# Feed-forward block with shared expert rows: coefficients posted to the partner's partition and tile, look-ups masked four tiles at a time, and the pairing steps of units 1 to 3 moved

## The edit

- The second look-up goes. Before, a guest's coefficient was added into a table by expert (`post_gates`, `collect`), and the host looked it up again by expert. Now the guest works out from the found name the partner's partition (`place_p`) and its unit and pick (`place_k`); `post` multiplies the one-hot of `place_p` with the coefficients placed by `place_k`, and `gates`, now 128 by 64, holds the sum at the host's own partition and tile.
- The look-up's result is masked 4 tiles at a time on VectorE (`cut`, 128 by 512), and ScalarE adds up each tile's 128 values (`sum_up`); before, VectorE did both, tile by tile (`read_out`).
- In unit 0 a pick can now be guest to a later pick of unit 0 as well; before only to one of units 1 to 3.
- The steps of unit 1 are spread over U3 and V0, those of units 2 and 3 over V1 and V2, in both orders (VectorE's and `beside`); `mark(2)` goes from U3 to behind it.

```diff
-        gates = fixed("gates", [P, NKEY])
+        gates = fixed("gates", [P, UNITS * TOPK])
-        found = fixed("found", [P, TOPK])
+        found = fixed("found", [P, 2, TOPK])
+        posts = fixed("posts", [P, TOPK, UNITS * TOPK])
...
@@ -682,35 +682,31 @@
                         m = pe.transpose(tr[:, group % 2, P * q:P * q + P], hot_a[:, 4 * group + q, :], ident)
                     m.then_inc(first_turned, 1)
 
-            def look_up(unit, again=False):
-
-                if again:
-                    pe.wait_ge(gates_ready, unit + 1)
-                else:
-                    pe.wait_ge(table_ready, 1)
-                for group in range(4):
-                    n = n_look(unit, group, again)
+            def look_up(unit, lo=0, hi=4):
+
+                pe.wait_ge(table_ready, 1)
+                for group in range(lo, hi):
+                    n = 4 * unit + group
                     if n < 2:
                         pe.wait_ge(ln_set, 8)
                     else:
                         pe.wait_ge(look_read, n - 1)
-                    if not again:
-                        pe.wait_ge(first_t_ready, 4 * unit + group + 1)
+                    pe.wait_ge(first_t_ready, n + 1)
                     for q in range(4):
-                        m = pe.matmul(z[:, group % 2, P * q:P * q + P], hot_at[:, 4 * group + q, :],
-                                      (gates if again else table)[:, :], start=True, stop=True)
+                        m = pe.matmul(z[:, group % 2, P * q:P * q + P], hot_at[:, 4 * group + q, :], table[:, :],
+                                      start=True, stop=True)
                     m.then_inc(looked, 1)
 
-            def post_gates(unit):
-
-                pe.wait_ge(gates_weighed, unit + 1)
+            def post(unit):
+
+                pe.wait_ge(posts_ready, unit + 1)
                 if unit == 0:
                     pe.wait_ge(keys_read, UNITS - 1)
                 else:
                     pe.wait_ge(gates_ready, unit)
                 for k in range(TOPK):
-                    m = pe.matmul(yps[:, 0:NKEY], hot_a[:, k, :], claims[:, k, :], start=k == 0, stop=k == TOPK - 1)
-                m.then_inc(gated, 1)
+                    m = pe.matmul(yps[:, 0:UNITS * TOPK], hot_a[:, k, :], posts[:, k, :], start=k == 0, stop=k == TOPK - 1)
+                m.then_inc(posted, 1)
 
             for unit in range(1, UNITS):
                 unit_queries(unit)
@@ -729,14 +725,16 @@
                 claim_experts(unit)
             turn_first(0)
             look_up(0)
-            post_gates(0)
+            post(0)
             for b in range(2):
                 pe.matmul(sc[:, b, :], alpha_i[:, :], x1[:, b, :], start=True, stop=False)
             beside = {
-                (0, 3): lambda: (turn_first(1), look_up(1)), (0, 6): lambda: post_gates(1), (0, 8): lambda: look_up(1, True),
-                (0, 15): lambda: turn_first(2), (1, 0): lambda: look_up(2), (1, 2): lambda: post_gates(2),
-                (1, 4): lambda: look_up(2, True),
-                (1, 7): lambda: (turn_first(3), look_up(3)), (1, 9): lambda: post_gates(3), (1, 11): lambda: look_up(3, True),
+                (0, 2): lambda: turn_first(1), (0, 3): lambda: look_up(1, 0, 2), (0, 6): lambda: look_up(1, 2, 3),
+                (0, 7): lambda: look_up(1, 3, 4), (0, 13): lambda: post(1),
+                (1, 2): lambda: turn_first(2), (1, 3): lambda: look_up(2, 0, 2), (1, 4): lambda: look_up(2, 2, 3),
+                (1, 5): lambda: look_up(2, 3, 4), (1, 10): lambda: post(2),
+                (1, 14): lambda: turn_first(3), (1, 15): lambda: look_up(3, 0, 2), (2, 0): lambda: look_up(3, 2, 3),
+                (2, 1): lambda: look_up(3, 3, 4), (2, 6): lambda: post(3),
             }
             for unit in range(UNITS):
                 for k in range(TOPK):
@@ -889,9 +887,19 @@
                 for group in range(4):
                     act.wait_ge(first_turned, 4 * unit + group + 1)
                     if unit:
-                        act.wait_ge(looked, n_look(unit - 1, group, unit > 1) + 1)
+                        act.wait_ge(looked, 4 * unit - 3 + group)
                     act.activation(hot_at[:, 4 * group:4 * group + 4, :].rearrange("p k s -> p (k s)"), tr[:, group % 2, :],
                                    ACT.Copy).then_inc(first_t_ready, 1)
+
+            def sum_up(unit):
+
+                for group in range(4):
+                    act.wait_ge(look_cut, 4 * unit + group + 1)
+                    for q in range(4):
+                        k, c = 4 * group + q, P * q
+                        m = act.activation(z[:, group % 2, c:c + P], z[:, group % 2, c:c + P], ACT.Copy,
+                                           accum_out=found[:, unit % 2, k:k + 1])
+                    m.then_inc(look_read, 1)
 
             def table_out():
 
@@ -915,12 +923,15 @@
             table_out()
             unit_gelu(0)
             first_out(0)
+            sum_up(0)
             unit_gelu(1)
             unit_gelu(2)
             first_out(1)
-            first_out(2)
+            sum_up(1)
             unit_gelu(3)
-            first_out(3)
+            for unit in range(2, UNITS):
+                first_out(unit)
+                sum_up(unit)
             act.activation(root_warm[:, :], con[:, 0:1], ACT.Sqrt)
             norm_root(2)
 
@@ -1220,79 +1231,70 @@
                 if unit == 0:
                     dve.wait_ge(claimed, UNITS)
                 else:
-                    dve.wait_ge(first_turned, 4 * unit)
-                    dve.wait_ge(gated, unit)
+                    dve.wait_ge(posted, unit)
                 one_hot(hot_a, unit, 0).then_inc(again_ready, 1)
                 link(one_hot(hot_b, unit, 1))
 
-            def read_out(unit, dst, again=False):
-
-                for group in range(4):
-                    n = n_look(unit, group, again)
-                    dve.wait_ge(looked, n + 1)
-                    for q in range(4):
-                        k, c = 4 * group + q, P * q
-                        m = dve.scalar_tensor_tensor(out=z[:, group % 2, c:c + P], in0=z[:, group % 2, c:c + P], scalar=1.0,
-                                                     in1=hot_b[:, k, :], op0=ALU.mult, op1=ALU.mult,
-                                                     accum_out=dst[:, k:k + 1])
-                    m.then_inc(look_read, 1)
-                dve.wait_ge(look_read, n_look(unit, 3, again) + 1)
+            def cut(unit, group):
+
+                dve.wait_ge(looked, 4 * unit + group + 1)
+                bank = z[:, group % 2, :].rearrange("p (q b) -> p q b", q=4)
+                dve.tensor_tensor(bank, bank, hot_b[:, 4 * group:4 * group + 4, :], ALU.mult).then_inc(look_cut, 1)
 
             def decide(unit):
 
-                read_out(unit, found)
-                link(dve.tensor_tensor(other[:, :], found[:, :], names(unit), ALU.subtract))
+                dve.wait_ge(look_read, 4 * unit + 4)
+                link(dve.tensor_tensor(other[:, :], found[:, unit % 2, :], names(unit), ALU.subtract))
                 dve.scalar_tensor_tensor(out=eid[:, :], in0=half_id[:, unit, 0, :], scalar=float(NKEY), in1=half_id[:, unit, 1, :],
                                          op0=ALU.mult, op1=ALU.add)
                 dve.tensor_copy(other_i[:, 0, :], other[:, :])
-                if unit == 0:
-                    dve.tensor_scalar(later[:, :], other[:, :], CLAIM + TOPK * P - 0.5, None, ALU.is_gt)
-                else:
-                    dve.tensor_tensor(later[:, :], other[:, :], names(unit), ALU.is_gt)
+                dve.tensor_tensor(later[:, :], other[:, :], names(unit), ALU.is_gt)
                 link(dve.tensor_scalar(few[:, :], other[:, :], CLAIM + PICKS - 0.5, None, ALU.is_lt))
                 dve.scalar_tensor_tensor(out=paired[:, :], in0=other[:, :], scalar=CLAIM - 0.5, in1=few[:, :],
                                          op0=ALU.is_gt, op1=ALU.mult)
-                dve.tensor_scalar(other_i[:, 1, :], other_i[:, 0, :], T - 1, None, ALU.bitwise_and)
                 link(dve.tensor_tensor(guest[:, :], later[:, :], few[:, :], ALU.mult))
-                dve.tensor_copy(token[:, :], other_i[:, 1, :])
-                dve.tensor_tensor(host[:, :], paired[:, :], guest[:, :], ALU.subtract)
                 dve.scalar_tensor_tensor(out=expert_v[:, unit, :], in0=guest[:, :], scalar=float(ABSENT), in1=eid[:, :],
                                          op0=ALU.mult, op1=ALU.add).then_inc(expert_v_ready, 1)
+                dve.tensor_tensor(host[:, :], paired[:, :], guest[:, :], ALU.subtract)
+                dve.tensor_scalar(other_i[:, 1, :], other_i[:, 0, :], T - 1, None, ALU.bitwise_and)
+                dve.tensor_scalar(other_i[:, 2, :], other_i[:, 0, :], P - 1, None, ALU.bitwise_and)
+                link(dve.tensor_scalar(other_i[:, 3, :], other_i[:, 0, :], 7, None, ALU.logical_shift_right))
+                dve.tensor_copy(token[:, :], other_i[:, 1, :])
```

(99 more changed lines are left out.)

## The program it belongs to

```python
def _peer_chunk(xc, w_peer_q, sub_keys_1, sub_keys_2, expert_u, expert_v):
    q = (xc @ w_peer_q).reshape(C, PEER_HEADS, 2, HALF_KEY)
    s1 = einsum('chd,nd->chn', q[:, :, 0], sub_keys_1)
    s2 = einsum('chd,nd->chn', q[:, :, 1], sub_keys_2)
    ...
    best, pos = lax.top_k(cand, TOPK)
    eidx = take_along_axis(cidx, pos, axis=-1).reshape(C, PEER_HEADS * TOPK)
    g = softmax(best)
    h = einsum('cd,ced->ce', xc, expert_u[eidx])
    a = gelu(h) * g
    return einsum('ce,ced->cd', a, expert_v[eidx])
```

## The kernel as it stood

| what | before |
|---|---|
| median of 3 runs | 740.25 us (739.45 to 742.08) |
| the profiled execution's own time | 738.98 us |
| its span on the slowest core (core 1) | 737.2 us |
| spans of the 8 cores | 729.1 to 737.2 us |
| busy: PE, DVE, ACT, POOL | 499.1, 372.7, 65.2, 200.6 us |
| moved by DMA | 241.43 MB, mean 328 GB/s |
| last U3 product on VectorE begins | 587.7 us |
| V tiles multiplied by TensorE from 596.7 to 652.1 us | 11 |
| last V tile's products begin | 727.5 us |

### One profiled run, no edit

The page is one execution under the profiler, slowest core; times in us unless marked ns, Lnnn a source line. Parts: engine busy times, 40 slices in busy tenths (PEclk is TensorE's granted clock), DMA queues, the critical chain, the costliest instruction groups (busy, mean ns, idle before and its releaser), DMA issues. The chain is left out here.

```text
span 737.2 us, 6679 instructions; the slowest of 8 cores (729.1 to 737.2 us)
## 1 busy us (share of the span) xinstructions
PE 499.1 (68%) x2604; PEld 221.4 (30%) x2604; DVE 372.7 (51%) x854; ACT 65.2 (9%) x139; POOL 200.6 (27%) x135
## 2 busy tenths in 40 slices
PE   3899998998666766597913035043668579799974
PEld 0122333333111212255602034030444255543211
DVE  0500497411000100249789999999989757640002
ACT  0000012542000010011010001000100000100000
POOL 0000000000000000005383455668855823135400
PEclk9899999999999999897856565566879889999998
DMA  8999999999999999999999999999999999869994
GB/s 241 339 343 337 346 337 338 343 341 340 337 344 343 339 345 339 342 339 342 341 329 342 343 338 337 321 332 339 345 335 341 325 342 343 294 210 325 347 340 156
DMA packets 35221, 241.43 MB, mean 328 GB/s; under 512 B 5186, under 2 KB 5442, under 8 KB 5990
## 3 DMA queue, kind: packets, MB, share of 16 engines
q0 software_dynamic: 18432, 124.92, 49.8%
q1 hardware_dynamic: 16758, 116.09, 46.4%
HBM read 249.78 MB, written 0.52 MB: 340 GB/s over the span
## 5 line engine op out<-in xcount | busy, mean ns | idle before, releaser
L381 POOL DMA_INDIRECT ring<-exp_u,expert x64 | 111.8, 1746 | 288.0 <-DVE expert L1186 209.9
L752 PE MATMUL sc<-ring,spread 128*64 128x512 f32 x512 | 124.0, 633 | 41.7 <-DMA ring<-exp_v,expert_v 41.7
L1305 DVE SCALAR_TENSOR_TENSOR ring<-ring,x 128x2048 f32<-128x2048 f32 x64 | 143.2, 2289 | 11.4 <-DMA ring<-exp_u,expert 11.2
L385 POOL DMA_INDIRECT ring<-exp_v,expert_v x64 | 87.3, 1365 | 83.3 <-PE sc L752 69.5
L415 PE MATMUL z<-ring,xT 128*64 128x512 f32 x384 | 90.6, 602 | 19.9 <-DMA ring<-weights 19.8
L752 PEld LDWEIGHTS sc<-ring,spread 128*64 128x64 f32 x512 | 35.9, 143 | 120.9 <-issue 61.4
L668 PE MATMUL sc<-claims,hot_a 128*128 128x128 f32 x128 | 21.7, 349 | 53.8 <-DVE claims L1203 53.8
L712 PE MATMUL yps<-claims,hot_a 128*128 128x128 f32 x128 | 24.2, 376 | 33.9 <-DVE claims L1203 33.9
L415 PEld LDWEIGHTS z<-ring,xT 128*64 128x64 f32 x384 | 24.4, 136 | 72.3 <-issue 36.9
L415 PE MATMUL z<-ring,mT 128*64 128x512 f32 x128 | 31.0, 604 | 16.2 <-DMA ring<-weights 15.4
L1109 DVE BATCH_NORM_STATS2 bank_stat<-sc 128x6 f32<-128x512 f32 x2 | 1.4, 700 | 72.7 <-PE sc L752 72.6
(11 more groups left out here) (247 smaller groups left out, 528.2 us busy)
## 6 DMA issues: line engine op xcount, KB each, us to landing
ring<-weights SPq DMA_DIRECT2D x108, 1024.0 KB, 33.6
xT<-x_t SPq DMA_DIRECT2D x1, 1152.0 KB, 11.7
ring<-exp_u,expert POOLq DMA_INDIRECT x64, 24.9
ring<-exp_v,expert_v POOLq DMA_INDIRECT x64, 24.7
out<-y SPq DMA_DIRECT2D x2, 256.0 KB, 2.1
xT<-x_t SPq DMA_DIRECT2D x1, 384.0 KB, 3.7
par<-params SPq DMA_DIRECT2D x1, 272.0 KB, 14.3
con<-consts SPq DMA_DIRECT2D x1, 172.0 KB
```

The costliest lines, as they stand in the source:

```text
L381: pool.indirect_dma_start(ring[n % RING][:, :], None, exp_u, bass.IndirectOffsetOnAxis(ap=expert[:, unit, k:k + 1], axis=0)).then_inc(gath ...
L385: pool.indirect_dma_start(ring[n % RING][:, :], None, exp_v, bass.IndirectOffsetOnAxis(ap=expert_v[:, unit, k:k + 1], axis=0), bounds_chec ...
L752: m = pe.matmul(sc[T * e:T * e + T, b, :], spread[:, unit, k, :], w[:, c:c + B], start=False, stop=last)
L1305: dve.scalar_tensor_tensor(out=row, in0=row, scalar=1.0, in1=x2[:].rearrange("p c f -> p (c f)"), op0=ALU.mult, op1=ALU.mult, accum_out=hi ...
```

## Timing with the edit

Run time went down by 0.98%.

The kernel after took 732.12 us (median, 731.64 to 736.26) against 740.27 us before: a ratio of 0.9902, 95% interval 0.9883 to 0.9921. The forecast was 730.4 us with a range of 727.0 to 736.0.

What follows compares the result with a forecast made beforehand. Transfers of expert rows were taken to bound the kernel where the change acts. Closing the hole (8.4 us) and unit 0's skipped rows (1.5 us) made 9.9 us: 740.25 becomes 730.4 us, range 727.0 to 736.0.

Steps and rivals of the forecast that it cites:

- What bounds the kernel: V tiles: expert-row transfers bound it, 3.1 us a tile at 341 GB/s, against 1.73 us of TensorE's own work.
- the hole: 640 to 670 us, DMA share down to 0.44 and 0.74: 7.0 MB moved where 341 GB/s gives 10.2, 9.4 us lost.
- the work removed: Units 2 and 3: second look-ups, the 3.57 us wait for weighed claims, half the moving columns of a 5.46 us sum go.
- The cost of VectorE's `send`: VectorE's send gains a wide one-hot and costs about as much as before.
- The hole's worth, 8.4 us: 640 to 670 us: the hole closes nearly whole; of 9.4 us lost, 1 us is left standing.
- The skipped rows, 1.5 us: Guests inside unit 0 skip 76 more rows, 0.6 MB, 1.8 us on full DMA engines, of which 1.5 counted.
- The way to the other side, 743 us: Unit 1's late layout and unit 2's waits on three engines starve the ring some 12 us, not 9; slower's chance 0.04.

## Looking back

### Why the forecast of the time held, and where its terms were off

**The main cause.** The kernel gained 8.2 us (740.27 to 732.12, ratio 0.9902), most of it because the steps of units 2 and 3 no longer stand close together in front of the V tiles, so TensorE frees ring slots in time and the DMA engines do not run dry at 640 to 660 us. With the old steps merely moved to spread places the kernel took 735.4 us, 5.4 us less than the kernel before beside it (ratio 0.9926): about three quarters of the gain. With the new steps at the old places it took 745.9 us (ratio 1.0063), slower than before. The rest of the gain is the rows (0.83 MB on core 1, 0.71 MB on the mean of the cores) that unit 0 now skips: without them the kernel took 2.26 us more in runs side by side, and 2.0 us more on the mean of the cores.

**What bounds the kernel: right.** The forecast said that transfers bound it, that TensorE at 1.73 us a tile would keep ahead of 3.1 us of transfer, and that the packed steps made the hole. The DMA share in the windows at 640 and 650 us went from 0.44 and 0.74 to 0.98 and 1.00, and DMA idle time from 600 us to the last 12 us of the stream from 7.8 to 0.6 us (mean of the cores).

**What closes the hole: only half right.** The forecast credited two things together, the work removed (second look-up, the wait for the weighed claims, half of the sum's columns) and the spread places. The removed work brought no measurable time here: with spread places the old steps, second look-up and all, leave 0.8 us idle in that stretch, the new ones 0.6 us. Half of the sum's columns saved 0.05 us (3.79 against 3.84 us at the same clock). The wait in front of the sum was not removed but only hidden by the new places. At the old places the new steps make the hole larger, 13.0 us where it was 7.8, since their chain from look-up to sum passes through three engines and takes longer: 9.5 us from the end of the look-up's products to the start of the sum, where it was 7.2 us. TensorE waits 5.92 us in front of each sum, where it was 3.6 us, and then runs the sum at the lower clock, in 7.09 us where it was 5.46 us.

**The cost of VectorE's `send`: nearly right, and it speaks against the step above.** The forecast said that `send`, which prepares what the guests post, would cost about as much as before. It took 5.2 us in place of 4.6, and `decide` before it, the choice of guest and host, 2.1 in place of 1.3. With the same work in front of the sum, the wait could not go. It only matters when TensorE stands still in front of the sum: with one unit's steps spread over 16 tiles, the wait is 0 and 0.77 us.

**The hole's worth, 8.4 us: too high.** Moving the steps alone brought 5.4 us (740.73 to 735.37). The hole did close; part of the time was given back at the end. In the last 12 us of the stream the DMA engines idle 6.0 us on the mean of the cores where it was 2.6 us: they no longer finish together, and the last tile waits for the last of them. In the profiles of kernels whose hole was closed and that skipped rows, this tail was 5.7 to 6.1 us, two repeats included; in the two with a hole of 7.8 and 13.0 us it was 2.6 and 2.9 us. So 3.4 of the 7.2 us won in the hole went to the tail. The account closes on the mean of the cores: with the steps moved alone the idle time fell by 7.0 us in the hole and 0.9 us ahead of it and rose by 3.4 us in the tail, 4.5 us in all, and the mean span over all runs fell by 4.9 us (735.8 to 730.9). A single profile shows this less well: the start of the last V tile's products moved by 2.1 us only in that kernel's, since the same bytes took 2.4 us more of busy time, and two profiles of the kernel after differ as much (339.8 and 341.0 GB/s at full share). That the hole had levelled the engines, by letting the ones behind catch up 60 us ahead of the end, fits the kernels here but was not tested by itself. Uneven skipping explains it at most in part: with every row gathered the tail was still 4.4 us.

The Trainium skill, "DMA: Bandwidth & Descriptors", section "Latency and other measured facts", says that DMA engines 7 and 15 are usually slower than the others in traces and gives a cause only as a guess. The uneven tail fits this; the rows here show the mean over 16 engines, so which of them came last is open.

**The skipped rows, 1.5 us: too low.** The forecast shared the skips equally among the combinations of guest and host unit, which gave 0.6 MB for the new one, and took 0.3 us off its 1.8 us without a row for that. The new combination skipped 0.83 MB on core 1 and 0.71 MB on the mean of the cores, and the side-by-side runs put it at 2.26 us. With every row gathered the kernel took 29.1 us more for 10.14 MB (one run), so a skipped row is worth about its bytes in full, though it leaves a small packet.

**The way to the other side, 743 us: it did not come.** It needed unit 1's late layout to starve the ring of 14 buffers, and the steps of unit 2 to wait for one another on three engines. In the trace VectorE laid unit 1 out by 585.4 us, V unit 1's first tile was multiplied at 590.7 us, and the DMA share from 560 to 640 us was 0.98 to 1.01 in windows of 10 us. The second half of the mechanism is real at other places: such waits are what made 745.9 us of the new steps at the old ones. The forecast gave it little because the ring holds 14 tiles, 43 us; at the old places the same ring did not prevent a hole of 13.0 us.

In sum, 8.4 + 1.5 = 9.9 us were forecast; 5.4 + 2.3 = 7.7 us came by the parts, 8.2 us in the whole. That the time fell inside the range rests on the right cause of the hole and, in part, on luck: the hole's term was 3.0 us too high and the rows' term 0.8 us too low, and what was credited to the removed work came from the places.

### What to carry to other kernels

When a ring of buffers hides transfers, what an in-order engine does between its tiles cost nothing here as long as the tiles in arrears did not use up the ring (runs of 5 and 10 tiles left no hole, one of 26 did); look first at how densely such steps are placed, and only then at making them cheaper. A shorter step whose chain crosses more engines can be the slower one where the consumer stands still before it. When you close a hole in a stream of DMA, look at its end too: part of the gain can reappear there as engines that no longer finish together.

### What the runs showed of the hardware beyond this

- The same 32 matmul instructions of the sum take 3.79 us at a granted clock of 1.00 and 7.09 us at 0.50, after TensorE had waited 5.92 us with little work before it. The wait in front of this small step so cost twice: once itself, once in the step, 3.3 us.
- At full clock, 32 matmul instructions with 128 moving columns took 3.84 us and 32 with 64 columns 3.79 us. The 32 weight loads beside the latter were busy 3.65 us. Halving the columns of these small products bought 0.05 us.
- A gather with out-of-range rows keeps its packet count (18,432 in every kernel here), with a packet under 512 B for each skipped row (102 more of them for 0.83 MB), and still saves its bytes' time: 29.1 us for 10.14 MB.
- Full DMA shares do not carry the same bytes everywhere: 324 to 344 GB/s in 10 us windows at shares of 0.98 to 1.00 in the kernel after, and in the kernel before 414 GB/s in one window of 2 us on core 7, just after its hole, and in one on core 6, near the end of the stream. The shares there were 1.04 and 0.98; one above 1 shows how roughly 2 us are measured. The Trainium skill, "Perfetto Trace Analysis", section "Roofline", says that a core can draw more than its 358 GB/s share when the other core of its pair is idle; 414 GB/s is above that share, but no run here shows what the other core did at that moment.
